# Decoder layer on eight cores: memory rows loaded behind the key heads and split among the input panels, raw weight slots over the other half of the tokens

**Trace summary.** How to read it: one execution, slowest core, us unless ns; L and a number is a source line. 1 busy time by engine, 2 the same in 40 slices (tenths; PEclk the granted TensorE clock), 3 DMA queues, 4 the chain that set the end, 5 groups by cost and what they waited for, 6 DMA issues and landing times.

```text
span 787.0 us, 10431 instructions; the slowest of 8 cores (781.6 to 787.0 us)
## 1 busy us (share of the span) xinstructions
PE 743.4 (94%) x3861; PEld 516.6 (66%) x3861; DVE 634.9 (81%) x662; ACT 527.6 (67%) x651; POOL 287.8 (37%) x255
## 2 busy tenths in 40 slices
PE   4899999999999879999999899999999999999985
PEld 3899998675676437967656566665566665545643
DVE  3968434849967799665599899999899998898986
ACT  4945133558747787464497788878688877677775
POOL 1000001100401340100019768594756847282861
PEclk9999999999999999999899999999999999999999
DMA  9962224998998999999999999999999999999992
GB/s 246 329 208 79 84 81 119 194 309 264 339 316 257 317 280 291 319 317 344 318 332 342 317 341 321 335 328 327 347 320 343 323 336 324 338 337 311 336 331 90
DMA packets 62330, 224.12 MB, mean 285 GB/s; under 512 B 7547, under 2 KB 7625, under 8 KB 61744
## 3 DMA queue, kind: packets, MB, share of 16 engines
q1 hardware_dynamic: 59920, 216.91, 86.2%
q0 software_dynamic: 2208, 6.48, 2.9%
q10 hardware_dynamic: 152, 0.07, 0.0%
HBM read 221.95 MB, written 1.48 MB: 284 GB/s over the span
## 4 chain that ended last, share of the span: by engine, by line
PE 63%; DMA 15%; DVE 14%; ACT 3%; POOL 2%; issue 2%; SPq 0%; ACTq 0%; DVEq 0%
PE ps L934 34%; PE ps L916 14%; DVE w_lo L1337 12%; PE ps L1291 8%; DMA w_raw<-in_wall 7%; DMA more_raw<-in_wall 4%; DMA mv_t<-in_wall 3%; ACT w_hi L632 2%; PE ps L947 2%; DMA m_raw<-in_mem 2%; DVE m_lo L1630 1%; PE ps L958 1%; PE ps L1252 1%; POOL st_out L587 1%; PE ps L1080 0%
## 5 line engine op out<-in xcount | busy, mean ns | idle before, releaser
L1337 DVE TENSOR_TENSOR w_lo<-w_raw,w_hi 128x1024 fp32r<-128x1024 f32 (+1 forms) x194 | 247.4, 1302 | 79.1 <-ACT w_hi L632 75.6
L632 ACT ACTIVATE w_hi<-w_raw 128x1024 fp32r<-128x1024 f32 (+2 forms) x196 | 202.7, 1045 | 121.1 <-PE ps L934 52.8
L934 PE MATMUL ps<-w_hi,c_hi 128*74 128x512 f32 (+1 forms) x368 | 146.0, 397 | 7.5 <-DVE w_lo L1337 5.7
L934 PE MATMUL ps<-w_hi,c_lo 128*74 128x512 f32 (+1 forms) x368 | 143.7, 391 | 0.0
L934 PE MATMUL ps<-w_lo,c_hi 128*74 128x512 f32 (+1 forms) x368 | 143.5, 390 | 0.0
L1337 DVE TENSOR_TENSOR w_lo<-more_raw,w_hi 128x1024 fp32r<-128x1024 f32 (+1 forms) x92 | 124.5, 1381 | 5.1 <-ACT w_hi L632 4.7
L632 ACT ACTIVATE w_hi<-more_raw 128x1024 fp32r<-128x1024 f32 (+1 forms) x92 | 95.6, 1045 | 24.0 <-DMA more_raw<-in_wall 12.0
L934 PEld LDWEIGHTS ps<-w_hi,c_hi 128*74 128x74 f32 x368 | 52.8, 143 | 51.1 <-DVE w_lo L1337 22.7
L587 POOL COPY st_out<-ext 128x8 f32<-128x8 f32 (+1 forms) x22 | 31.6, 1438 | 117.6 <-ACT ext L857 117.4
L934 PEld LDWEIGHTS ps<-w_lo,c_hi 128*74 128x74 f32 x368 | 52.8, 144 | 30.7 <-issue 0.4
L1291 PE MATMUL ps<-w_hi,h_hi 128*74 128x512 f32 x172 | 68.5, 398 | 2.3 <-DVE w_lo L1337 2.2
(11 more groups left out here) (347 smaller groups left out, 1412.6 us busy)
## 6 DMA issues: line engine op xcount, KB each, us to landing
w_raw<-in_wall SPq DMA_DIRECT2D x188, 512.0 KB, 11.6
more_raw<-in_wall SPq DMA_DIRECT2D x87, 512.0 KB, 17.9
y_raw<-in_wall SPq DMA_DIRECT2D x26, 512.0 KB, 16.8
row_raw<-in_wall SPq DMA_DIRECT2D x25, 512.0 KB, 18.2
mk_t<-in_wall SPq DMA_DIRECT2D x22, 512.0 KB, 11.7
mv_t<-in_wall SPq DMA_DIRECT2D x21, 512.0 KB, 12.3
kc<-in_wall SPq DMA_DIRECT2D x11, 512.0 KB, 18.5
vc<-in_wall SPq DMA_DIRECT2D x10, 512.0 KB, 18.8
```

Of the source, the lines that this page charges most:

```text
L632: nc.scalar.activation(dst, src, ACT.Copy).then_inc(hi_ready, 1)
L934: m = nc.tensor.matmul(out, a[:, k, s:e], w, start=first and b == 0 and t == 0, stop=last and b == len(ks) - 1 and t == 2)
L1337: tt(w_lo[:, n % SP, 0:w], raw_of(n), w_hi[:, n % SP, 0:w], ALU.subtract).then_inc(lo_ready, 1)
```

**Old kernel.**

- time before, median of 3 runs: 790.15 us (789.33 to 791.11)
- profiled execution, its time: 788.87 us
- its span, slowest core: 787.0 us (cores 781.6 to 787.0)
- busy: PE, DVE, ACT, POOL: 94%, 81%, 67%, 37%
- mean DMA rate: 285 GB/s, 224.12 MB
- chain that ended last: PE 63%, DMA 15%, DVE 14%

**Reference program.**

```python
def rms_norm(x, g): ...            # x / sqrt(mean(x*x) + eps) * g

def mem_kv(mem, g, w_kv):          # mem: 256 rows of 2048
    kv = rms_norm(mem, g) @ w_kv   # 2048 x 1024
    k, v = jnp.split(kv, 2, axis=-1)
    ...

def decoder_layer(x, mk, mv, ...):
    # mix: z = rms_norm(x) @ w_in (2048 x 5128), four token mixers, then @ w_out (2048 x 2048)
    x = x + mix
    x = x + cross_attend(rms_norm(x, norm_cross), mk, mv, w_q, w_o)
    ffn, ffn_st = conv_ffn(rms_norm(x, norm_ffn), w_up, w_fconv, w_down, ffn_prefix)
    x = x + ffn                    # w_up 2048 x 11008, w_down 5504 x 2048
```

**Patch.** The tokens are laid out by halves, so that both parts (hi and lo) of the first half are one area, and both parts of the second half another. After the key heads only the second half is read. The memory rows and their split forms lie over the first half: they are loaded once the key heads are used, and squared and split in pieces in the panels `U_O`, `U_AV` and `U_AU`, with the sum of squares on VectorE instead of GpSimd. Over the second half lie eight raw slots (`after_raw`) that join at `U_AFTER`, and the 4 slots of `U_MIXED` go. The late slots are 5 instead of 4. `x_raw` moves onto the mixers' area, tiles of the cross attention and of the feed-forward part are placed anew, and the gain rows `fn_bc` are loaded near the end instead of after the output panels.

```diff
-MORE, LATE, MIXED = 8, 4, 4
-S_MORE, S_LATE, S_MIXED = RAW, RAW + MORE, RAW + MORE + LATE
-N_SLOTS = S_MIXED + MIXED
+AFTER, MORE, LATE = 8, 8, 5
+S_AFTER, S_MORE, S_LATE = RAW, RAW + AFTER, RAW + AFTER + MORE
+N_SLOTS = S_LATE + LATE
 KV_SLOTS = [S_LATE, S_LATE + 1]
-U_MIXED = U_OUT[3] + 8 + SP + RAW
-U_MORE = [U_MV + 4 * _q + SP + RAW + MIXED + -1 for _q in range(MORE // 2)]
+U_AFTER = U_AU + 8 + SP + RAW + len(KV_SLOTS)
+U_MORE = [U_MV + 4 * _q + SP + RAW + AFTER - 1 for _q in range(MORE // 2)]
...
+U_NORM = U_UP[NG - 2]
+FN_SLOTS = [S_LATE + 2, S_LATE + 3]
+JOIN = {U_AFTER: range(S_AFTER, S_AFTER + AFTER), U_KEYS: [S_LATE, S_LATE + 2], U_LATE: [S_LATE + 1, S_LATE + 3, S_LATE + 4]}
...
-        a_hi = at("a_hi", R_X, [P, KD, T], F32R)
-        a_lo = at("a_lo", R_X + XB, [P, KD, T], F32R)
-        x_raw = at("x_raw", R_X + XB, [P, KD, T])
+        a_all = at("a_all", 0, [P, 4, KD, TH], F32R)
+        a_hi, a_lo = Tokens(a_all, 0), Tokens(a_all, 1)
+        after_raw = at("after_raw", 2 * HB, [P, AFTER, UNIT])
...
-                elif n == U_MIXED:
-                    sp.wait_ge(used, U_OUT[3] + 8)
+                elif n == U_AFTER:
+                    sp.wait_ge(used, U_AU + 8)
...
+                if h == 0:      # GpSimd, after the first head's state is out
+                    pool.wait_ge(used, U_KV[-1][1] + 1)
+                    for n in range(4):
+                        pool.dma_start(m_raw[:, 4 * n:4 * n + 4, :], ins["mem"][:, 4 * n:4 * n + 4, :]).then_inc(m_in[n], 16)
...
             pool.wait_ge(used, U_AU + 8)
+            pool.wait_ge(yd_ready, 1)
             pool.dma_start(x_tok[:, :], ins["x_tok"]).then_inc(xt_in, 16)
-            for n in range(4):
-                pool.dma_start(m_raw[:, 4 * n:4 * n + 4, :], ins["mem"][:, 4 * n:4 * n + 4, :]).then_inc(m_in[n], 16)
-            for n in range(M_PIECES):
...
+            def memory_high(k):          # ScalarE
+                if k % 4 == 0:
+                    act.wait_ge(m_in[k // 4], 16)
+                if k > 2:
+                    act.wait_ge(sq_added, KD + k - 2)
+                square = sqm_tmp[:, k % 2, :] if k else sqm_sum[:, :]
+                nc.scalar.activation(square, m_raw[:, k, :], ACT.Square).then_inc(sq_done, 1)
+                nc.scalar.activation(m_hi[:, k, :], m_raw[:, k, :], ACT.Copy, scale=gain(V_MEM, k)).then_inc(act_hi, 1)
...
+            for k in range(6):
+                past(U_O + k)
+                memory_high(k)
...
+            for k in range(6, 9):
+                past(U_AV + k - 5)
+                memory_high(k)
...
+            for k in range(9, 12):
+                past(U_AV + k - 4)
+                memory_high(k)
...
+            for k in range(12, KD):
+                past(U_AU + k - 11)
+                memory_high(k)
...
+            def memory_low(k):           # VectorE
+                dve.wait_ge(sq_done, KD + k + 1)
+                dve.wait_ge(act_hi, KD + k + 1)
+                stt(m_lo[:, k, :], m_raw[:, k, :], gain(V_MEM, k), m_hi[:, k, :], ALU.mult, ALU.subtract).then_inc(act_lo, 1)
+                if k > 1:
+                    dve.wait_ge(sq_added, KD + k - 1)
+                if k:
+                    tt(sqm_sum[:, :], sqm_sum[:, :], sqm_tmp[:, k % 2, :], ALU.add).then_inc(sq_added, 1)
...
-            past(U_O + 5)
+            memory_low(0)
+            for k in (1, 2, 3):
+                past(U_O + 2 + k)
+                memory_low(k)
             for h in range(H):
                 if h == 2:
+                    past(U_O + 6)
+                    memory_low(4)
                     past(U_O + 7)
+                    memory_low(5)
...
+            for k in range(6, 9):
+                past(U_AV + k - 4)
+                memory_low(k)
...
+            for k in range(9, KD):
+                past(U_AV + k - 3)
+                memory_low(k)
```

More of the change, by code:

```diff
@@ L108 @@
     WIDTH[_n] = 8 * GC
-M_PIECES = KD // 2
 X_PIECES = [(0, 1), (1, 2), (2, 4), (4, 8), (8, 12), (12, 16)]
@@ L128 @@
 U_LATE = U_MORE[-1] + 7
-JOIN = {U_MIXED: range(S_MIXED, N_SLOTS), U_KEYS: [S_LATE, S_LATE + 2], U_LATE: [S_LATE + 1, S_LATE + 3]}
+U_NORM = U_UP[NG - 2]
+FN_SLOTS = [S_LATE + 2, S_LATE + 3]
+JOIN = {U_AFTER: range(S_AFTER, S_AFTER + AFTER), U_KEYS: [S_LATE, S_LATE + 2], U_LATE: [S_LATE + 1, S_LATE + 3, S_LATE + 4]}
 for _q, _n in enumerate(U_MORE):
@@ L136 @@
         _ring = [_x for _x in _ring if _x[0] not in KV_SLOTS]
+    if _n == U_NORM:
+        FN_LAST = max(_x[1] for _x in _ring if _x[0] in FN_SLOTS)
+        _ring = [_x for _x in _ring if _x[0] not in FN_SLOTS]
     _ring = [(_s, -1) for _s in JOIN.get(_n, ())] + _ring
@@ L183, in __call__, with __init__, __getitem__, both @@
         self.eng.wait_ge(self.sem, self.n)
+class Tokens:
+    def __init__(self, tile, part):
+        self.tile, self.part = tile, part
+    def __getitem__(self, at):
+        _, k, t = at
+        half = t.start // TH
+        assert t.stop <= TH * (half + 1)
+        return self.tile[:, 2 * half + self.part, k, t.start - TH * half:t.stop - TH * half]
+    def both(self, k):
+        return self.tile[:, self.part::2, k, :]
 class Place:
@@ L207, in at @@
             return nc.alloc_sbuf_tensor_at(name, shape, dt, offset=base + offset)
-        XB = KD * T * 4
-        R_X = 0
-        a_hi = at("a_hi", R_X, [P, KD, T], F32R)
-        a_lo = at("a_lo", R_X + XB, [P, KD, T], F32R)
-        x_raw = at("x_raw", R_X + XB, [P, KD, T])
-        keep = Place(at, 2 * XB, end)
+        HB = KD * TH * 4
+        a_all = at("a_all", 0, [P, 4, KD, TH], F32R)
+        a_hi, a_lo = Tokens(a_all, 0), Tokens(a_all, 1)
+        after_raw = at("after_raw", 2 * HB, [P, AFTER, UNIT])
+        keep = Place(at, 4 * HB, end)
         w_raw = keep.take("w_raw", [P, RAW, UNIT])
@@ L219, in build @@
         cst = keep.take("cst", [P, N_CST])
+        dead = Place(at, keep.last + C_SEL * 4, keep.last + C_MS * 4)
+        sqm_tmp = dead.take("sqm_tmp", [P, 2, NM])
+        sqm_sum = dead.take("sqm_sum", [P, NM])
+        rs_m = at("rs_m", dead.last, [P, NM])
         vec = keep.take("vec", [P, N_VEC])
@@ L223, in build @@
         R_B = keep.pos
+        x_raw = at("x_raw", R_B, [P, KD, T])
         mix = Place(at, R_B, end)
@@ L240, in build @@
         q_int = mix.take("q_int", [P, H, NQ])
+        assert mix.pos >= R_B + KD * T * 4
         c_smp = mix.take("c_smp", [P, H, E1])
@@ L298, in build @@
         cv_t, db = q_t, bc_int
-        big = Place(at, R_X, 2 * XB)
+        big = Place(at, 0, 2 * HB)
         m_hi = big.take("m_hi", [P, KD, NM], F32R)
@@ L305, in build @@
         m_raw = at("m_raw", big.last, [P, KD, NM])
[L306 to L316, removed]
-        junk = gone.take("junk", [NQ, GW])
[L318 to L329, removed]
+        assert big.pos == MORE * UNIT * 4
+        old = Place(at, R_VTOK, R_DT)
+        c_lo = old.take("c_lo", [P, KD, NQ], F32R)
+        kc = old.take("kc", [P, H, NM])
+        fn_bc = at("fn_bc", old.last, [NQ, D])
+        vc = old.take("vc", [P, MT, GW])
+        prob = old.take("prob", [NPQ, H, NM])
+        prob_raw = at("prob_raw", old.last, [P, UNIT])
+        ss = old.take("ss", [NQ, 3, 4])
+        rsx = old.take("rsx", [NQ, 3])
+        rsm_c = old.take("rsm_c", [P, 4 * MT])
+        gone = Place(at, R_DT, R_ROWS)
+        x_tok = gone.take("x_tok", [NQ, D])
+        c_hi = gone.take("c_hi", [P, KD, NQ], F32R)
+        xg = gone.take("xg", [P, 2, 4, NQ])
+        o_lo = gone.take("o_lo", [P, H, NQ], F32R)
+        junk = gone.take("junk", [NQ, GW])
+        h_lo = [at(f"h_lo{k}", gone.pos + k * GRP * NQ * 4, [P, GRP, NQ], F32R) for k in range(2)]
+        zq = gone.take("zq", [NQ, GW])
+        gone.pos = max(gone.pos, gone.last + 2 * GRP * NQ * 4)
         top = [gone.take("top_p", [NPQ, H]), gone.take("top_s", [NT, H])]
@@ L332, in build @@
         p_sum = [gone.take("sum_p", [NPQ, H]), gone.take("sum_s", [NT, H])]
[L333 to L338, removed]
+        yy = Place(at, R_ROWS, R_Y_END)
+        prob_s = yy.take("prob_s", [NT, H, NM])
+        pt_p = yy.take("pt_p", [P, H * MT, NPQ])
+        pt_s = yy.take("pt_s", [P, H * MT, NT])
+        qc = yy.take("qc", [P, H, NQ])
+        o_hi = yy.take("o_hi", [P, H, NQ], F32R)
         tail = Place(at, R_Y_END, end)
@@ L342, in build @@
         st_out = tail.take("st_out", [P, 2 * NG, GRP, 4])
-        ffn = Place(at, R_FFN, R_ROWS)
+        tmp = tail.take("tmp", [P, GRP, NQ - 2])
+        hid = tail.take("hid", [P, GRP, NQ - 2])
+        h_hi = [tail.take(f"h_hi{k}", [P, GRP, NQ], F32R) for k in range(2)]
+        ffn = Place(at, R_ROWS, R_Y_END)
+        zf = [ffn.take(f"zf{k}", [NQ, GW]) for k in range(2)]
         e_t = [ffn.take(f"ext{k}", [P, GRP, NQ]) for k in range(2)]
         cvf = [ffn.take(f"cvf{k}", [P, GRP, NQ - 2]) for k in range(2)]
[L346 to L350, removed]
         ps = ctx.enter_context(nc.psum_tensor("ps", [P, 8, 512], F32))
@@ L433, in build @@
```

(50 more changed lines are left out.)

**Effect.** The edit hardly moved the run time (+0.24%).

| | before | after |
|---|---|---|
| time, median of 20 runs | 789.29 us | 791.52 us |
| ratio to before, 95% interval | | 1.0024 (1.0017 to 1.0031) |
| profiled execution: span of the slowest core | 787.0 us | 791.4 us |
| the same, median of the eight cores' spans | 784.2 us | 787.5 us |
| busy VectorE, ScalarE | 634.9, 527.6 us | 635.5, 529.3 us |

The account below looks back on a forecast made before the run. TensorE was taken to bound the key heads and first two panels, arriving weight bytes the output panels onward. Gains of 6.1, 3.7 and 2.2 us, less 0.5, made 11.5 us: 778.7 us, range 770 to 788 us.

Parts of the forecast that it names:

- The transfers have room behind the key heads: Behind the key heads transfers run at 194 and 243 against 342 GB/s; moving 2.10 MB there gains 6.1 us.
- Up to 2.7 us for the splits in the gate panel, 0.5 us in the sum: Output-gate panel: 6.2 us of VectorE work against 3.5 us free costs up to 2.7 us; 0.5 us taken off gain.
- The output panels lose 12 us that come back: From the output panels on: 6.1 us from moved memory rows, 3.7 and 2.2 us from filled dips, together 12.0 us.
- The strongest way to the other side: In the panels: weight units delayed 6.1 us, splits 2.7 us; one or no dip filled, 789 or 792.9 us; slower 0.07.

**Why the prediction was wrong.**

**The main cause.** The kernel became 0.24% slower because the memory rows were moved into a stretch, right behind the key heads, whose transfers had next to no room for them, and because their splits were made there with only two tiles in turn for the squares. By the medians over the eight cores of the profiled execution, TensorE reached the pooling matmuls (in the panel `U_AV`) 14.3 us later (244.9 against 230.6 us), 11.2 us of that already at the mLSTM numerators, which close the gate panel (174.3 against 163.1 us). It got back 10.2 us from the pooling matmuls to the sum of the memory's squares (61.6 against 71.8 us). The rest stayed until the end. Three runs size the loss. With four tiles for the squares instead of two the kernel took 787.39 us, where one with two tiles (and tiles of their own for the last two heads' state) took 791.24 us in the same comparison. With four tiles and the state's own tiles the ratio to the kernel before was 0.9991 (0.9976 to 1.0007), and with half of the memory rows loaded 50 us later besides (130.7 and 181.6 us are the first and last issue) it was 0.9958 (0.9944 to 0.9972); the numerators came at 170.7 and 168.1 us. With all of the rows and their first splits moved behind the numerators, these came at 162.6 us, as before the change.

**"The transfers have room behind the key heads": this step failed.** The prediction read the 194 and 243 GB/s between 135 and 165 us as room, against 342 GB/s later, and took 6.1 us off for moving 2.10 MB there. The same rows of the trace have DMA shares (the mean busy share of the core's 16 DMA engines) of 1.02 and 0.96: the engines were busy while they moved so little. With the memory rows put there, 234, 224 and 291 GB/s in the three windows from 135 to 180 us make 11.2 MB, where 194, 243 and 296 GB/s had made 11.0 MB. So nearly all that the memory rows got was taken from the weights, whose queue moved 8.2 MB in that time instead of 9.9 MB. The queues of the stretch 135 to 150 us show what the memory rows did (queue: packets, MB, share of 16 engines; issues: count, KB each, median us to landing), before the change:

```profile
q1 hardware_dynamic: 721, 2.64, 96.7%
q0 software_dynamic: 121, 0.25, 4.7%
...
w_raw<-in_wall SPq DMA_DIRECT2D x5, 512.0 KB, 13.5
```

and after it:

```profile
q0 software_dynamic: 616, 2.12, 57.3%
q1 hardware_dynamic: 366, 1.36, 39.8%
...
w_raw<-in_wall SPq DMA_DIRECT2D x4, 512.0 KB, 21.4
```

The weights' queue got 1.36 MB instead of 2.64 MB, and a weight unit took 21.4 us instead of 13.5 us. The two queues shared the engines instead of one waiting for the other. The Trainium skill, DMA: Bandwidth & Descriptors, section Queues, rings and completion order, says that a DMA engine takes turns between the queues that have work for it, a packet (a group of descriptors) at a time. That both queues had a large share of the same 15 us, 57.3% and 39.8%, agrees with turns; how long a turn is, no run here shows.

Nor was there room a little later. With all memory rows loaded only behind the numerators, and their first splits moved with them, the numerators came at 162.6 us as before the change, and then the way to the pooling matmuls took 74.8 us instead of 67.5 us. At 340 GB/s the 2.10 MB are 6.2 us, which as an estimate would be most of those 7.3 us; the run moved splits too and doesn't part the two. So the 6.1 us that the prediction took off for the move were not to be had in either place.

**"Up to 2.7 us for the splits in the gate panel, 0.5 us in the sum": mis-sized.** The term, 6.2 us of work against 3.5 us free, added up VectorE's work and compared it with VectorE's free time. The work was even less than that: a split took 0.48 us and a sum 0.42 us in the median, 4.9 us for six and five of them. What counted was the order between two engines that each work in sequence. ScalarE could square a piece only when VectorE had added the square of two pieces before, and VectorE's addition stood behind its split of the weight unit that ScalarE had just rounded. Once both were behind, the work of one couldn't overlap with that of the other, and a unit took 3.85 us. With four tiles the numerators came 3.9 us and the pooling matmuls 6.5 us sooner than in the changed kernel. VectorE was busy for only 8.40 and 11.39 of 15 us in the changed kernel between 150 and 180 us: its free time was not the limit.

**A wait that looked guilty and wasn't.** VectorE stood for 9.0 us for the store of the second head's state, 19.88 us under way. With tiles of their own for the last two heads' state the kernel took 791.24 us (ratio 1.0025, where the changed kernel has 1.0024), since a weight unit of 20.43 us stood in the same place.

**"The output panels lose 12 us that come back": right in size, wrong in one cause.** The prediction added 6.1 us for the rows' transfer and 5.9 us for two dips in the DMA rate that the leaving splits and eight early slots would fill. 10.2 us came back. The dips of 257 and 292 GB/s filled to 349 and 329 GB/s, but with the eight slots joining only behind the last output panel it was 346 and 336 GB/s, and the time 791.63 us. So the early slots were worth nothing measurable, and the memory work that left is the cause that remains. VectorE was busy there for 15.00 and 14.11 of 15 us before the change, which points to its splits; no run moves them alone. That a sum of bytes came near 10.2 us is in part luck: the stretch from the pooling matmuls to the memory's squares took 61.5 or 61.6 us in all seven changed kernels, whenever slots and rows came. The changed kernel's chain of waits stands on no transfer in it; from 253.07 to 272.39 us it runs over ScalarE and VectorE, which make most of the memory's last ten splits there, so a part of the moved work is still on the path.

**"The strongest way to the other side": the right mechanisms, 789 to 792.9 us.** The prediction named the delay of the weight units (6.1 us) and of the splits (2.7 us) as its rival. It gave "slower" a chance of 0.07, having taken the room for granted. The measured 791.52 us lies in that range, but by other sizes, and so in part by luck: both dips filled, and the delays were 14.3 us together, the clock's part below among them, instead of 8.8 us.

**The clock made the stall dearer.** TensorE's granted clock was 0.69, 0.84 and 0.90 in the windows from 150 to 195 us, where it had been 1.00; TensorE was short of work in the first two (busy for 10.51 and 11.74 of 15 us) and busy again in the third (14.96). From 172 to 176 us TensorE was busy for 0.92 of 4 us, and from 176 to 180 us, when the numerators began, the clock was 0.52, near the lower of its two levels (1.2 instead of 2.4 GHz). The numerators' matmuls took up to 495 ns, where their median had been 273 ns. With the other matmuls up to the next wait they took 15.34 us in the chain (176.18 to 191.52), where the same ones took 12.04 us before the change (164.49 to 176.53). By the medians the changed kernel lost 3.1 us from the numerators to the pooling matmuls (70.6 against 67.5 us), about as much. In the kernel whose load came late, the clock was 1.00 there and the median 273 ns.

**What stays open.** Why DMA moves only 194 GB/s at a share of 1.02 between 135 and 150 us before the change wasn't tried. Nor is it settled how much of the 7.3 us, which the panels lost with all rows loaded late, is transfer and how much is splits. The 11.2 us at the numerators aren't parted exactly either: four tiles take 3.9 us off, loading half of the rows later 2.6 us more with the state's own tiles in both kernels, and the rest went only when all of the rows and their splits went. And with half of the rows late the kernel (0.9944 to 0.9972) isn't clear of the one with four tiles alone (0.9962 to 0.9986).

**What to carry to other kernels.**

Read the DMA share (how busy the DMA engines are) before the rate: a low rate at a share near 1 was hardly any room here, and the second queue put there took its part from the first. Bytes moved from one full stretch to another are no gain by themselves. When work that two in-order engines hand to each other is put among other work, look for the tile whose reuse makes the first wait for the second in the same round, and give it enough tiles to run past that; and before blaming the longest wait, ask what lands at the same moment behind it.

**What the runs showed of the hardware that I had not expected.**

- With 2.12 MB instead of 0.25 MB on the second queue in the same 15 us, the weights' queue fell from 2.64 to 1.36 MB, and the latency of a 512 KB unit rose from 13.5 to 21.4 us, while the sum rose only from 2.91 to 3.50 MB (at a busy share of 0.98 instead of 1.02, so a share near 1 doesn't fix the rate).
- The window from 150 to 165 us, in which TensorE was busy for 10.51 of 15 us, had a granted clock of 0.69, and it was still 0.90 from 180 to 195 us, in which TensorE was busy for 14.96 us again.
- The stretch from the pooling matmuls to the memory's squares took 61.5 or 61.6 us in all seven changed kernels, although they began it between 237.4 and 244.9 us. I had expected the slots to change its length; they didn't.
